# Giving out the weight ring in single 8 KB units, and splitting every weight block on VectorE

**Profiler page.** How to read it: one execution, slowest core, us unless ns; L and a number is a source line. 1 busy time by engine, 2 the same in 40 slices (tenths; PEclk the granted TensorE clock), 3 DMA queues, 4 the chain that set the end, 5 groups by cost and what they waited for, 6 DMA issues and landing times.

```text
span 1038.4 us, 12009 instructions; the slowest of 8 cores (1028.6 to 1038.4 us)
## 1 busy us (share of the span) xinstructions
PE 988.9 (95%) x4666; PEld 818.7 (79%) x4666; DVE 606.2 (58%) x548; ACT 476.0 (46%) x615; POOL 384.5 (37%) x293
## 2 busy tenths in 40 slices
PE   3999999999999999998999999999999999979986
PEld 2987788878888888877888888888777888867764
DVE  5893644644655554561565436873464476589865
ACT  6733333333334333341547135554454465477653
POOL 4788678668634443411000001361001001036542
PEclk8999999999999999999999999999999999999998
DMA  8246777686624314336995436424630589989991
GB/s 254 71 135 239 255 262 259 238 276 233 206 77 147 117 41 162 128 135 207 327 329 185 157 126 219 162 85 129 202 100 23 174 204 278 316 236 307 298 314 40
DMA packets 110040, 198.71 MB, mean 191 GB/s; under 512 B 6432, under 2 KB 58144, under 8 KB 109984
## 3 DMA queue, kind: packets, MB, share of 16 engines
q1 hardware_dynamic: 108400, 192.70, 56.9%
q10 hardware_dynamic: 1584, 5.24, 2.2%
HBM read 157.03 MB, written 40.89 MB: 191 GB/s over the span
## 4 chain that ended last, share of the span: by engine, by line
PE 63%; DMA 17%; POOL 9%; DVE 4%; ACT 2%; SPq 2%; issue 2%; POOLq 0%; ACTq 0%; DVEq 0%
PE ps L1580 19%; PE ps L1582 19%; PE ps L1581 19%; DMA down_raw<-in_ffn_w_down 6%; DMA down_steps<-down_raw 5%; POOL down_sums L670 5%; DMA ring_def<-in_ffn_w_up 2%; POOL hid_sums L658 1%; DMA down_steps<-hid_sums 1%; PE ps L1836 1%; PE ps L1819 1%; DMA unit_raw<-in_ffn_w_gate 1%; POOL block_sums L623 1%; SPq L530 1%; DVE ring_def_r L1163 1%
## 5 line engine op out<-in xcount | busy, mean ns | idle before, releaser
L1580 PE MATMUL ps<-rights,left_ring 128*128 128x512 f32 (+1 forms) x636 | 243.4, 383 | 4.6 <-ACT sum L871 2.4
L1582 PE MATMUL ps<-rights,left_ring 128*128 128x512 f32 (+1 forms) x636 | 242.4, 381 | 0.0
L1581 PE MATMUL ps<-rights,left_ring 128*128 128x512 f32 (+1 forms) x636 | 242.3, 381 | 0.0
L1580 PEld LDWEIGHTS ps<-rights,left_ring 128*128 128x128 f32 x636 | 119.7, 188 | 30.4 <-DVE left_ring L1220 4.7
L1581 PEld LDWEIGHTS ps<-rights,left_ring 128*128 128x128 f32 x636 | 119.7, 188 | 22.9
L1582 PEld LDWEIGHTS ps<-rights,left_ring 128*128 128x128 f32 x636 | 119.5, 188 | 23.0
L1220 DVE TENSOR_TENSOR left_ring<-block_sums,left_ring 128x512 fp32r<-128x512 f32 x84 | 84.3, 1011 | 49.9 <-ACT left_ring L824 49.8
L1163 DVE TENSOR_TENSOR ring_def_r<-ring_def,ring_def_r 128x2048 fp32r<-128x2048 f32 (+1 forms) x36 | 83.1, 2322 | 47.1 <-ACT ring_def_r L760 46.9
L1220 DVE TENSOR_TENSOR left_ring<-unit_raw,left_ring 128x512 fp32r<-128x512 f32 x63 | 63.0, 1002 | 62.8 <-ACT left_ring L824 62.8
L824 ACT ACTIVATE left_ring<-unit_raw 128x512 fp32r<-128x512 f32 x63 | 38.9, 629 | 123.4 <-PE ps L1582 54.2
L760 ACT ACTIVATE ring_def_r<-ring_def 128x2048 fp32r<-128x2048 f32 (+1 forms) x39 | 72.7, 1889 | 43.0 <-DMA ring_def<-down_steps 29.3
(11 more groups left out here) (328 smaller groups left out, 2222.0 us busy)
## 6 DMA issues: line engine op xcount, KB each, us to landing
ring_def<-down_steps SPq DMA_DIRECT2D x25, 512.0 KB, 7.9
unit_raw<-in_ffn_w_gate SPq DMA_DIRECT2D x22, 512.0 KB, 7.7
unit_raw<-in_ffn_w_up SPq DMA_DIRECT2D x22, 512.0 KB, 7.1
down_raw<-in_ffn_w_down SPq DMA_DIRECT2D x11, 1024.0 KB, 6.6
down_steps<-down_sums SPq DMA_DIRECT2D x11, 1024.0 KB, 5.8
down_steps<-hid_sums SPq DMA_DIRECT2D x11, 768.0 KB, 5.2
ring_def<-in_w_in SPq DMA_DIRECT2D x14, 512.0 KB, 4.9
ring_gh<-down_steps SPq DMA_DIRECT2D x12, 512.0 KB, 12.7
```

The costliest lines, as they stand in the source:

```text
L1580: pe.matmul(dst, lh, rh, start=first, stop=False, skip_group_check=read_on_the_way)
L1581: pe.matmul(dst, lh, rl, start=False, stop=False, skip_group_check=read_on_the_way)
L1582: return pe.matmul(dst, ll, rh, start=False, stop=last, skip_group_check=read_on_the_way)
```

**Old kernel.**

| | before |
|---|---|
| runs, us | 1039.64, 1038.44, 1168.59 (median 1039.64) |
| the profiled execution's own time, us | 1040.2 |
| its span (slowest core, core 1), us | 1038.4 |
| spans of the 8 cores, us | 1028.6 to 1038.4 |
| PE busy | 988.9 us, 95% |
| DVE busy | 606.2 us, 58% |
| ACT busy | 476.0 us, 46% |
| POOL busy | 384.5 us, 37% |
| DMA moved | 198.71 MB, mean 191 GB/s |
| chain that ended last | PE 63%, DMA 17%, POOL 9%, DVE 4% |

**Reference program.**

```python
n = rmsnorm(h, mix_pre_g);  u, vg, q, k, vs = split(n @ w_in)
out_a = chunked_sgu(gelu(u), gelu(vg), ...);  out_b = stick_breaking_attention(q, k, vs)   # 8 heads
h = h + rmsnorm(concat(rmsnorm(out_a), rmsnorm(out_b)) @ w_out)
# cross-attention into 256 memory tokens, 4 heads
h = h + rmsnorm(softmax((rmsnorm(h) @ xa_w_q) K^T / 16) V @ xa_w_o)   # K, V = rmsnorm(mem) @ xa_w_kv
h = h + 0.5 * rmsnorm((silu(n2 @ w_gate) * (n2 @ w_up)) @ w_down)     # n2 = rmsnorm(h), 2816 hidden columns
h = rmsnorm(h)
```

**Change tried.** From the first K block of the memory on, places are replaced by units: each block names the unit for its raw part (and its low part, written over it) and, apart from that, the unit for its high part. SyncE waits only for the raw unit before it loads. ScalarE waits for the high unit just before it makes the high part. For each unit `unit_free` waits until its last holder has been used by TensorE, or until other data that lay there is dead. Landings are counted on 11 semaphores in turn, at most one load ahead on each. GpSimd makes no low parts any more; VectorE makes all. In the heads the splits of the second K block and of the first V block of the memory stand at later places in the programs of ScalarE and VectorE.

```diff
-        places = list("MGKILDFEAH" * 2 + "MGKILDFEAG" + "ILEDAMKFE" + "DA" + "FE" + "DAFEAF" + "EADG" + "HIFE" + "A" + "JKHI" + "FED"
-                      + "GAJKHIFED" * len(stream))
+        LANDINGS = "GHIJKLMDEAF"
+        places = list("MGKILDFEAH" * 2 + "MGKILDFEAG" + "ILEDAMKFE" + "DA" + "FE" + "DAFEAF")
+        UNITS_FROM = N_MK[0]
+        RAW_UNITS = ("E0 E1 A0 D0 D1 F0 F1 G0 G1 H0 H1 E0 E1 D1 J1 J0 F1 G0 D0 I0 I1 A1 H0 F0 H1 K0 E1 D1 L0 E0 J0 K1 "
+                    "M1 G0 G1 D0 J1 H0 F0 A0 I1 E1 F1 E0 J0 K0 A1 G0 I0 L0 M0 F0 A0").split()
+        HI_UNITS = ("A1 J0 I0 I1 A1 J1 J0 K0 K1 A1 F0 K0 A0 G1 K1 E0 A0 G1 J1 M0 A0 F1 I0 M0 A0 I1 A1 F1 I0 M0 H1 K0 "
+                    "A1 D1 I0 L0 M0 H1 K1 M1 D1 G1 D0 J1 H0 H1 K1 M1 D1 I1 E1 G1 D0").split()
...
+        def last_holder(unit, before):
+            return max((m for m in range(before) if unit in (raw_unit[m], hi_unit[m])), default=None)
...
         def ring_raw(n):
-            return ring_mem[places[n]][0]
+            return units[raw_unit[n]][0]
 
         def ring_hi(n):
-            return ring_mem[places[n]][1]
+            return units[hi_unit[n]][1]
 
         def ring_lo(n):
-            return ring_mem[places[n]][2]
+            return units[raw_unit[n]][1]
...
+        X_READ, M_READ = (ring_used, used(N_K[1])), (ring_used, used(N_MV[1] + 1))
+        FIRST_FREE = {"J0": (sb_att["z"], SBH // 2), "J1": (sb_att["z"], SBH), "K0": (sb_att["av"], SBH),
+                      "K1": (sb_att["av"], SBH), "L0": (xatt["logits"], 2), "M0": M_READ, "M1": M_READ,
+                      **{u: X_READ for u in ("G0", "G1", "H0", "H1", "I0", "I1")}}
+
+        def unit_free(engine, unit, n):
+
+            m = last_holder(unit, n)
+            if unit in FIRST_FREE and (m is None or m < UNITS_FROM):
+                engine.wait_ge(*FIRST_FREE[unit])
+            else:
+                engine.wait_ge(ring_used, used(m))
...
             def ring_load(n):
-                if PREVIOUS[n] is not None:
+                if n >= UNITS_FROM:
+                    unit_free(sp, raw_unit[n], n)
+                    if LANDED[n] > 32:
+                        sp.wait_ge(ring_full[landing[n]], LANDED[n] - 32)
+                elif PREVIOUS[n] is not None:
                     sp.wait_ge(ring_used, used(PREVIOUS[n]))
                 for dst, src in stream[n](ring_raw(n)):
-                    sp.dma_start(dst, src).then_inc(ring_full[places[n]], 16)
+                    sp.dma_start(dst, src).then_inc(ring_full[landing[n]], 16)
...
             for n in range(N_Q + 2, len(stream)):
-                if n == places.index("G", N_V):
-
-                    sp.wait_ge(ring_used, used(N_K[1]))
-                elif n == places.index("J", N_V):
-                    sp.wait_ge(sb_att["z"], SBH)
-                elif n == places.index("K", N_V):
-                    sp.wait_ge(sb_att["av"], SBH)
                 ring_load(n)
...
-            for n in POOL_SPLITS:
-                pool_lo(n)
...
             def next_hi(n):
 
                 at = slice(0, block_width(n))
-                act.wait_ge(ring_full[places[n]], LANDED[n])
+                act.wait_ge(ring_full[landing[n]], LANDED[n])
+                if n >= UNITS_FROM:
+                    unit_free(act, hi_unit[n], n)
                 act.activation(ring_hi(n)[:, at], ring_raw(n)[:, at], ACT.Copy).then_inc(ring_hi_done, 1)
...
-            later = {0: [N_MK[0]], 1: [N_MK[1]], 3: [N_MV[0]], 6: [N_MV[0] + 1], 7: [N_WO, N_WO + 1]}
+            later = {0: [N_MK[0]], 4: [N_MK[1]], 6: [N_MV[0], N_MV[0] + 1], 7: [N_WO, N_WO + 1]}
...
-                block_ahead = [n for n in range(ahead + 3 * j, min(ahead + 3 * j + 3, len(stream)))
-                               if n not in POOL_SPLITS]
+                block_ahead = range(ahead + 3 * j, min(ahead + 3 * j + 3, len(stream)))
```

More of the change, by code:

```diff
@@ L287, in key_bank @@
             return (2, 3)[idx] if idx < 2 else idx % 2
[L289 to L298, removed]
+        units = {}
+        for names, plain, rounded in (("A", ring_a, ring_a_r), ("I", ring_i, ring_i_r), ("J", ring_j, ring_j_r),
+                                      ("K", ring_k, ring_k_r), ("L", ring_l, ring_l_r), ("M", ring_m, ring_m_r)):
+            for h in range(2):
+                units[f"{names}{h}"] = plain[:, h, :], rounded[:, h, :]
+        for names, plain, rounded in (("DEF", ring_def, ring_def_r), ("GH", ring_gh, ring_gh_r)):
+            for j, name in enumerate(names):
+                for h in range(2):
+                    units[f"{name}{h}"] = plain[:, j, h, :], rounded[:, j, h, :]
         def block_cols(name, c0):
@@ L361, in build @@
             N_DOWN.append(put(block_down(j)))
-        POOL_SPLITS = N_DOWN[1:-1]
         kept = {N_K[0]: N_U + 1, N_MV[0]: N_WO + 3, N_MV[0] + 1: N_WO + 3}
@@ L371, in used, with landed_count @@
             return consumed.index(n) + 1
-        places = list("MGKILDFEAH" * 2 + "MGKILDFEAG" + "ILEDAMKFE" + "DA" + "FE" + "DAFEAF" + "EADG" + "HIFE" + "A" + "JKHI" + "FED"
-                      + "GAJKHIFED" * len(stream))
[L375 to L378, removed]
+        LANDINGS = "GHIJKLMDEAF"
[5 more added lines that the diff above has]
+                    "A1 D1 I0 L0 M0 H1 K1 M1 D1 G1 D0 J1 H0 H1 K1 M1 D1 I1 E1 G1 D0").split()
+        places = places[:UNITS_FROM]
+        raw_unit = [p + "0" for p in places] + RAW_UNITS
+        hi_unit = [p + "1" for p in places] + HI_UNITS
+        landing = places + [LANDINGS[n % len(LANDINGS)] for n in range(len(RAW_UNITS))]
+        assert len(raw_unit) == len(hi_unit) == len(stream)
+        def last_holder(unit, before):
+            return max((m for m in range(before) if unit in (raw_unit[m], hi_unit[m])), default=None)
+        def landed_count(n):
+            return 16 * sum(block_width(m) // (SLOT // 2) for m in range(n + 1) if landing[m] == landing[n])
+        PREVIOUS = [last_holder(raw_unit[n], n) for n in range(len(stream))]
+        LANDED = [landed_count(n) for n in range(len(stream))]
         def last_in(place, before):
@@ L394, in build @@
         ring_hi_done, ring_used = sem("ring_hi_done"), sem("ring_used")
[L395 to L400, removed]
+        ring_lo_done = sem("ring_lo_done")
         own_result = sem("own_result")
@@ L716, in _ @@
             pool.tensor_tensor(var, var, half_pow[:, 0:G], ALU.pow).then_inc(mix["rstd"], 1)
-            def pool_lo(n):
-                pool.wait_ge(ring_hi_done, n + 1)
-                pool.tensor_tensor(ring_lo(n), ring_raw(n), ring_hi(n).bitcast(F32), ALU.subtract).then_inc(lo_by_pool, 1)
             rstd_y(pool, merge, MERGE_COL, SW, 0)
@@ L1163, in next_lo @@
                 dve.tensor_tensor(ring_lo(n)[:, at], ring_raw(n)[:, at], ring_hi(n)[:, at].bitcast(F32), ALU.subtract)\
-                   .then_inc(lo_by_dve, 1)
+                   .then_inc(ring_lo_done, 1)
             def pre_norm(s, t, src, gain):
@@ L1695, in split_ready @@
             def split_ready(n):
-                pe.wait_ge(*split_done(n))
+                pe.wait_ge(ring_lo_done, n + 1)
             def turn_norm1(m):
```

**Outcome.** Change in run time: -0.56%.

The kernel with the change took 1037.71 us (median of 20 runs, 1027.56 to 1168.99), the kernel before 1039.59 us in 20 runs beside it. The ratio is 0.9944, with a 95% interval of 0.9925 to 0.9963: about 6 us faster, which is within 2%. In the two profiled executions, both undisturbed, the mean span of the eight cores fell from 1033.0 to 1022.7 us.

A forecast was written before the change was run, and what follows sets the result against it. It took TensorE, no longer the loads, to bound FFN2 after the change. Holes of 4.2 and 3.4 us and 1.5 us of clock sum to 9.1 us, less about 0.5 us for handoffs: 1031 us, between 1024 and 1040.

The forecast's parts named there:

- The loads no longer set FFN2; TensorE does.: In FFN2, the two DMA waits of 13 us each should vanish or overlap with matmuls, leaving TensorE as the limit.
- should fall at least to 2.54 us: VectorE's low parts for the G and H blocks, 3.85 us beside GpSimd, should reach the D to F blocks' time.
- Three blocks more during the heads, about 10 us of transfer.: In the attention heads, single units let three more blocks load, some 3 MB, about 10 us at 300 GB/s.
- 9.1 us: Sum TensorE could win back from 940 to 1020 us: holes of 4.2 and 3.4 us, some 1.5 us of clock.
- The term for 940 to 1000 us: TensorE's holes while waiting for FFN2's weights: 4.2 us to win back, 60.0 less 55.8.
- The terms for 1000 to 1020 us: TensorE's holes of 3.4 us, and some 1.5 us from the falling clock, 67 matmuls taking 16.6 instead of about 15.1 us.
- The way to the other side: ScalarE's gate and hidden copies stand behind unit waits: 1 to 2 us in each of eleven chunks, about 1050 us.

**Why the prediction came out as it did.**

The prediction said 1031 us, 8.6 us below the time before, with a range of 1024 to 1040. The median over all runs is 1037.7 us and the ratio gives 6 us; the median of the undisturbed runs is 1029.2 us. Direction and size were right, and one of the reasons was not.

**The main cause.** FFN2 had two limits at once, both slower than TensorE's 8.4 us per chunk. The weights landed late: a chunk's three blocks (3.1 MB) take 10.3 us at the 304 GB/s that the DMA engines moved without a pause from 940 to 1000 us, so that only a lead won earlier keeps them off the path; on one core ScalarE waited 18.3 us in these 60 us for landings. And VectorE was held up by GpSimd: GpSimd's low parts of 4.6 to 6.4 us ran in turn with VectorE's, not beside them, so that a low part of VectorE that takes 2.28 us alone took up to 6.38 us. The change takes away both. With the single units alone, GpSimd's low parts kept, the kernel ran at 0.9962 of the time before (about 4 us). ScalarE then waited for no landing on any core, but TensorE kept 3.4 to 4.1 us of holes in the 60 us from 940 us, with VectorE busy 58.6 of them on six of the eight cores. With the low parts moved to VectorE alone, the ratio was 0.9991, no difference, ScalarE waited 15.6 us for landings on one core in these 60 us, and TensorE kept its holes (mean 246.8 instructions, 244.8 before). With both there were none on any core, 273 instructions, and a mean span of the cores 10.3 us shorter.

**"The loads no longer set FFN2; TensorE does."** This is the step that failed. It holds for the whole change, but the prediction drew it from the storage alone and treated the move of GpSimd's low parts as something to be borne. The run with the units alone shows what would have followed: the loads were through by 1000 us on seven of the eight cores and VectorE set the pace. The same reasoning would have given 1031 us for that kernel too, and it took 1035.5 us undisturbed; that the number held was in this part luck. VectorE's sum per chunk could have been read from the trace of the kernel before. Core 1 there, VectorE (start us, us):

```profile
957.72 5.75 DVE L1163 TENSOR_TENSOR ring_gh_r<-ring_gh,ring_gh_r 128x2048 fp32r<-128x2048 f32 x1 [0.50 <-ACT ring_gh_r L760]
963.72 6.38 DVE L1163 TENSOR_TENSOR ring_a_r<-ring_a,ring_a_r 128x2048 fp32r<-128x2048 f32 x1
970.41 2.28 DVE L1163 TENSOR_TENSOR ring_k_r<-ring_k,ring_k_r 128x2048 fp32r<-128x2048 f32 x1
972.61 0.41 DVE L1565 TENSOR_TENSOR own_hid_lo<-ps,own_hid_hi 128x256 fp32r<-128x256 f32 x1
```

The first two each stood still beside a piece of GpSimd, for 3.5 and 4.1 us if the rest of their time is the usual 2.28. Two low parts of 2.28 us, one such standstill of 3.8 us in the mean, and the two small hidden pieces (0.47 and 0.41 us) are 9.2 us, above 8.4 us; with the units alone 248 of TensorE's instructions ran in 60 us, and at 38 to a chunk that is 9.2 us as well. All three low parts on VectorE with the same small pieces are 7.7 us, below it.

The Trainium skill has this rule in "SBUF — State Buffer", section "Who interferes with whom": a VectorE instruction with two SBUF inputs contends with a GpSimd instruction that reads SBUF, and the contention is an exclusive lock. The trace agrees: both low parts read two tensors in SBUF, and with the units alone VectorE's piece, begun 0.4 or 2.8 us after GpSimd's, ended 2.15 us after it in both pairs that were followed on core 1.

**VectorE's pieces "should fall at least to 2.54 us".** They fell to 2.28 us, so VectorE stayed off the path as forecast. The 2.54 us was itself a mean of pieces with and without GpSimd beside them.

**"Three blocks more during the heads, about 10 us of transfer."** Mis-sized and misplaced. The third waited for a unit that the last K weights held until about 815 us, so it was two blocks. When these two were held back, FFN2 still had no hole to speak of (0.25 us on one core). The lead that counts was won after the heads, by loads that start as soon as one unit is free: of the 4.3 MB more by 940 us in the mean of the cores, 3.4 MB were there without the two blocks. The two early blocks helped at another point, the landing of the norm's gains near 850 us (7.3 us, and 14.2 us without them).

**The holes, "9.1 us" in sum.** The term for 940 to 1000 us, 4.2 us of idle time, was too small: TensorE did 26 instructions more on the same core, about 5.8 us, because its busy time held delays too: 0.226 us to an instruction before, 0.220 after. The terms for 1000 to 1020 us (3.4 us idle and 1.5 us of lower clock) were there to be won: in the trace after, the last matmul of core 1 starts at 1015.76 us, and at 1029.13 us before. That is 13.4 us earlier, of which 2 us were won before FFN2 began (its first matmul starts at 920.50 instead of 922.52 us). Core 1, the slowest before, gained more than the mean of the cores (10.3 us).

**The way to the other side**, ScalarE held up by waits for units: it did not come about. From 940 to 1000 us ScalarE's splits on core 1 waited 0.8 us in all, for landings, and never for a unit.

**What to carry to other kernels.**

When the path runs through several engines at nearly the same pace, work out the time per step of each one, and of each pair that can't run at once; taking away the slowest alone shows only the next. Work given to GpSimd is no relief for VectorE when both read two tensors in SBUF: each piece made VectorE stand still for 3.5 to 4.1 us, and doing it there takes 2.28 us. And in a ring, reserve the space of a derived copy when the copy is made, not when its source is loaded, but make the assignment for that order: this one, with the space reserved at the load, made a kernel 40 us slower than the old places.

**What the runs showed of the hardware.**

- VectorE and GpSimd took strict turns on these subtractions of two tensors in SBUF. VectorE alone takes 2.28 us for 128 x 2048, GpSimd 4.6 to 4.9 us when it starts first and 6.4 us when it starts just behind VectorE. The record of the one that stands still shows it as busy: VectorE was "busy" 58.6 of 60 us with 27 instructions, and 53.3 us with 37 once GpSimd made no low parts.
- The landing time of a small transfer changed with the large ones around it: the 0.5 MB of broadcast gains took 7.3 us to land, and 14.2 us when the weights of the heads had been held back until 815 us. That the backlog did it is inferred from these two traces.
- A hole of a few microseconds costs more than itself: with the loads of the heads held back, after 2.8 us of idle time near 870 us the next matmuls started 0.43 us apart instead of 0.23 for about 3 us, the lower of the two clock levels, 1.2 instead of 2.4 GHz. In the whole change the slowest core's granted clock was 1.00 from 860 to 880 us.
- Undisturbed cores end in pairs, one some 4 to 8 us after its neighbour (1017.8 and 1025.1, 1018.9 and 1027.0 us after; 1028.6 and 1034.5, 1029.9 and 1033.7 before). No run here was made to find out why.
